# Stick breaking: tiles that several sums over later keys share are added on VectorE before the products with ones

## What was changed

For block 0, the query columns of block 2 need the spans of key blocks 1 and 2, and those of block 3 need key blocks 1, 2 and 3; for block 1, the columns of block 3 need key blocks 2 and 3. Before, each of these tiles went through a product with ones of its own. Now VectorE adds them first into a new buffer `tails` of 3 x 128 columns, and one product with ones takes the sum. Per head, 1280 columns of products with ones become 768, in five matmuls in place of six; the products with `suffix` stay. TensorE issues all four of those first, with the one product of block 2 that needs no addition, then waits for `tails`, then does blocks 1 and 0. VectorE has three additions of 128x128 more per head, placed between the semaphore `soft` and the mask on the logits.

```
-    with phase(nc, *EXTRA, ..., "logged", "soft", "cum_mm", ...) as (block, sems):
+    with phase(nc, *EXTRA, ..., "logged", "soft", "tails", "cum_mm", ...) as (block, sems):
...
                 for j in range(4):
                     bank, c = cum[j]
-                    mm = pe.matmul(banks[bank][:, c:c + width[j]], suffix, span(soft, h, j), start=True, stop=(j == 3))
-                    for later in range(j + 1, 4):
-                        off = c + (later - j) * P
-                        mm = pe.matmul(banks[bank][:, off:off + width[later]], core.ones[:, :], span(soft, h, later),
-                                       start=False, stop=(later == 3))
+                    pe.matmul(banks[bank][:, c:c + width[j]], suffix, span(soft, h, j), start=True, stop=(j == 3))
+                    if j == 2:
+                        pe.matmul(banks[bank][:, c + P:c + 2 * P], core.ones[:, :], span(soft, h, 3), start=False, stop=True)
+                pe.wait_ge(sems["tails"], h + 1)
+                for j in (1, 0):
+                    bank, c = cum[j]
+                    tail = (tails[:, P:3 * P], tails[:, 0:P])[j]
+                    pe.matmul(banks[bank][:, c + P:c + 2 * P], core.ones[:, :], span(soft, h, j + 1)[:, 0:P], start=False, stop=False)
+                    mm = pe.matmul(banks[bank][:, c + 2 * P:c + width[j]], core.ones[:, :], tail, start=False, stop=True)
                 mm.then_inc(sems["cum_mm"], 1)
...
                 own.tell(sems["soft"])
+                two, three = span(soft, h, 2), span(soft, h, 3)
+                own(dve.tensor_tensor(tails[:, 0:P], two[:, P:2 * P], three, ALU.add))
+                own(dve.tensor_tensor(tails[:, P:2 * P], span(soft, h, 1)[:, P:2 * P], two[:, 0:P], ALU.add))
+                own.settle()
+                own(dve.tensor_tensor(tails[:, 2 * P:3 * P], span(soft, h, 1)[:, 2 * P:3 * P], tails[:, 0:P], ALU.add))
+                own.tell(sems["tails"])
```

More of the change, by code:

```diff
@@ L2945, in stick_breaking @@
     cum, rel_banks = [(4, 0), (5, 0), (6, 0), (6, 256)], (0, 1, 2, 6)
-    rel, score = b["rel"], b["score"]
+    rel, score, tails = b["rel"], b["score"], b["tails"]
     qi, ki = p[:, tl["idx_q"], :], p[:, tl["idx_k"], :]
@@ L2955, in z_bank @@
         return banks[(0, 1, 2, 1)[j]][:, at:at + width[j]]
-    with phase(nc, *EXTRA, "rel_mm", "rel_out", "weighted", "z_mm", "z_out", "logged", "soft", "cum_mm", "less", "weights", "pv_mm", "y_out", "own", "own_act") as (block, sems):
+    with phase(nc, *EXTRA, "rel_mm", "rel_out", "weighted", "z_mm", "z_out", "logged", "soft", "tails", "cum_mm", "less", "weights", "pv_mm", "y_out", "own", "own_act") as (block, sems):
         @block.sync
@@ L3193, in block2_layer @@
                 core.wh = core.extra_high
-                with nc.sbuf_tensor(f"rel{layer}", [P, 4, T], F32) as b["rel"], nc.sbuf_tensor(f"stick_low{layer}", [P, 2, KD * P], F32R) as core.wl:
+                with nc.sbuf_tensor(f"rel{layer}", [P, 4, T], F32) as b["rel"], nc.sbuf_tensor(f"stick_low{layer}", [P, 2, KD * P], F32R) as core.wl, \
+                        nc.sbuf_tensor(f"tails{layer}", [P, 3 * P], F32) as b["tails"]:
                     stick_breaking(nc, core, b, p, Extra(
```

## The program it belongs to

```
def _stick_breaking_attention(q, k, v):
    ...
        z = jnp.einsum('bqhd,bshd->bhqs', q_blk, k).astype(jnp.float32) * scale
        strict = (s_pos[None, :] < t[:, None])[None, None]
        log_keep = jnp.where(strict, jax.nn.log_sigmoid(-z), 0.0)
        later = lax.cumsum(log_keep, axis=3, reverse=True) - log_keep
        a = jnp.where(strict, jnp.exp(jax.nn.log_sigmoid(z) + later), 0.0).astype(v.dtype)
        return jnp.einsum('bhqs,bshd->bqhd', a, v)
```

## Where the time went without the edit

| what | value |
|---|---|
| median of three runs | 3438.2 us |
| profiled execution, its own time | 3437.32 us |
| its span in the trace | 3435.5 us |
| TensorE busy (matmul) | 3327.2 us, 97% |
| VectorE busy | 1893.3 us, 55% |
| ScalarE busy | 1437.7 us, 42% |
| products with ones in one head of the first layer, as rows: six records of block 0, four of block 1, two of block 2 | 1.46, 0.82, 0.38 us |
| four products of 128x128 with the strict mask on VectorE, per head | 0.90 us |

### One profiled run, no edit

One profiled execution on the slowest core, in us unless ns is written; L12 is line 12 of the kernel. 1 busy time (PEld: TensorE's weight loads), 2 busy tenths in 40 slices (PEclk: granted clock), 3 DMA queues, 4 the chain that ended last, 5 costly groups with the idle time before them and its releaser, 6 DMA issues. The chain is left out here.

```text
span 3435.5 us, 53886 instructions
## 1 busy us (share of the span) xinstructions
PE 3327.2 (97%) x21860; PEld 2600.8 (76%) x21860; DVE 1893.3 (55%) x3265; ACT 1437.7 (42%) x2357; POOL 58.5 (2%) x44
## 2 busy tenths in 40 slices
PE   8999999999999999999999999999899999999998
PEld 6777688888877876887888878666587787566686
DVE  6645644677556446446774462367555632476455
ACT  6423423444255225334443233555543343655532
POOL 0010000000000100000000000000000000000000
PEclk9999999999999999999999999999999999999999
DMA  4224232323232223422223253022153432121341
GB/s 159 91 72 162 113 111 78 107 95 103 100 126 89 78 88 136 153 98 86 98 92 112 98 175 115 35 82 73 45 189 102 145 127 111 53 76 54 134 140 68
DMA packets 106821, 357.91 MB, mean 104 GB/s; under 512 B 12576, under 2 KB 12960, under 8 KB 103776
## 3 DMA queue, kind: packets, MB, share of 16 engines
q1 hardware_dynamic: 106592, 354.72, 30.4%
HBM read 309.98 MB, written 38.80 MB: 102 GB/s over the span
## 5 line engine op out<-in xcount | busy, mean ns | idle before, releaser
L224 PE MATMUL banks<-h_high,weights_high 128*128 128x512 f32 x2464 | 995.2, 404 | 35.4 <-DVE weights_low L245 26.5
L225 PE MATMUL banks<-h_low,weights_high 128*128 128x512 f32 x2464 | 971.0, 394 | 0.0
L226 PE MATMUL banks<-h_high,weights_low 128*128 128x512 f32 x2464 | 969.6, 393 | 0.0
L224 PEld LDWEIGHTS banks<-h_high,weights_high 128*128 128x128 f32 x2464 | 467.4, 190 | 149.2 <-DVE weights_low L245 27.8
L226 PEld LDWEIGHTS banks<-h_high,weights_low 128*128 128x128 f32 x2464 | 467.2, 190 | 102.9
L225 PEld LDWEIGHTS banks<-h_low,weights_high 128*128 128x128 f32 x2464 | 468.0, 190 | 97.9 <-issue 3.3
L217 DVE TENSOR_TENSOR weights_low<-ring,weights_high 128x1024 fp32r<-128x1024 f32 x134 | 167.2, 1248 | 306.4 <-ACT weights_high L212 305.4
L1694 ACT CAST weights_high<-ring 128x1024 fp32r<-128x1024 f32 (+2 forms) x124 | 141.0, 1137 | 463.0 <-PE banks L226 460.4
L1742 DVE TENSOR_TENSOR weights_low<-ring,weights_high 128x1024 fp32r<-128x1024 f32 (+2 forms) x124 | 164.6, 1327 | 299.2 <-ACT weights_high L1694 299.0
L212 ACT CAST weights_high<-ring 128x1024 fp32r<-128x1024 f32 x134 | 140.8, 1051 | 368.8 <-PE banks L226 363.8
L1870 ACT CAST weights_high<-ring 128x1024 fp32r<-128x1024 f32 (+1 forms) x116 | 132.9, 1145 | 333.4 <-PE banks L226 333.4
(11 more groups left out here) (456 smaller groups left out, 5025.9 us busy)
## 6 DMA issues: line engine op xcount, KB each, us to landing
ring<-in_in SPq DMA_DIRECT2D x136, 512.0 KB, 3.8
ring<-in_up SPq DMA_DIRECT2D x88, 512.0 KB, 3.2
ring<-in_gates SPq DMA_DIRECT2D x72, 512.0 KB, 3.5
x<-in_gates SPq DMA_DIRECT2D x58, 512.0 KB, 4.1
ring<-in_down SPq DMA_DIRECT2D x32, 704.0 KB, 4.1
ring<-in_out SPq DMA_DIRECT2D x32, 512.0 KB, 3.3
ring<-in_branch SPq DMA_DIRECT2D x16, 768.0 KB, 4.4
stored<-g_spill SPq DMA_DIRECT2D x16, 768.0 KB, 4.6
```

Source lines behind the costliest of these rows:

```text
L224: pe.matmul(bank, core.wh[:, half, w], high, start=start, stop=False)
L225: pe.matmul(bank, core.wh[:, half, w], low, start=False, stop=False)
L226: return pe.matmul(bank, core.wl[:, half, w], high, start=False, stop=stop)
```

## Expected

TensorE sets the pace for most of each head, but ScalarE's chain limits the gain: 0 + 0.5 + 0.5 + 0.87 = 1.9 us per layer, 3.7 us for two. 3438.2 - 3.7 = 3434.5 us, range 3431.6 to 3437.2.

## On the chip

The edit hardly moved the run time (-0.21%).

The changed kernel took 3430.49 us (median of 16 runs, 3426.74 to 3436.43); the kernel before, timed beside it in 16 runs, 3438.15 us (3434.06 to 3443.44). The medians are 7.7 us apart; the ratio is 0.9979 with a 95% interval of 0.9971 to 0.9987, which makes it 7.2 us less (4.5 to 10.0). Timed a second time, in 11 runs beside 33 of the kernel before, the same program gave 3432.88 against 3436.45 us, ratio 0.9988 (0.9979 to 0.9997), by the ratio 4.1 us less. The prediction was 3434.5 us.

What follows compares the result with a forecast made beforehand.

Steps and rivals of the forecast that it cites:

- TensorE time freed per head: Products with ones: dropping 512 of 1280 columns at 1.69 ns frees 0.87 us per head, 6.9 us over eight heads.
- ScalarE takes back part of it: Before products with values: ScalarE's unbroken chain limits gains in heads 0 to 3 to 0, 0.5, 0.5 and 0.87 us.
- Additions free on VectorE: Three new adds cost an estimated 0.9 us; VectorE idles some 5 us there, so no wait for them was expected.
- Gaps that lower the clock: New TensorE gaps ahead of products with values make its clock fall; six falls give about 3455 us; slower: 0.04.
- From the stage to the total: Whole kernel: 1.9 us per layer, 3.7 us for two, taken from 3438.2 us gives 3434.5 us, 0.11% less.

## Looking back

### Why the prediction was right in the stage and wrong in the total

**The main cause.** Taking 512 of 1280 columns of products with ones from each head shortened the stick-breaking stage by 1.76 us in the first layer and 1.73 us in the second (59.49 to 57.73 and 57.76 us, from the first sums to the next stage), 3.49 us in all. With the additions on VectorE kept but the old products put back, the stage took 59.47 us and the kernel 3436.29 us, ratio 1.0000 (0.9991 to 1.0009) to the kernel before: the gain comes from the products with ones, and not from the additions, the buffer or the semaphore.

**TensorE time freed per head: right.** 0.87 us was forecast from 1.69 ns a column. From its first sums to its first product with values head 3, where nothing else binds, gained 0.85 us, and with one cast of ScalarE moved out of the way heads 1 and 2 gained 0.85 and 0.86 us; over the eight heads that kernel's stages are 7.0 us shorter than before, where 6.9 us were to be freed.

**ScalarE takes back part of it: right.** The forecast gave 0, 0.5, 0.5 and 0.87 us to heads 0 to 3; 0.01, 0.44, 0.40 and 0.85 us came through, because the exponential of the weights stands in heads 0 to 2 at the end of a ScalarE chain that follows the logits of the next head and not the sums, and ends no earlier. TensorE now idles 1.49, 0.34 and 0.39 us for it. Head 1 gained less than its slack of 0.58 us, which left out the hand-over: in the changed kernel its products with values start 0.15 us after that exponential ends (2217.46 to 2217.61). With one cast of ScalarE moved behind that exponential the stage lost a further 1.75 and 1.78 us. The Trainium skill, page ScalarE: Activation LUTs, section "What ACT_TABLE_LOAD costs", gives a table load as about 1283 ns; the trace has 1.28 us, and three such loads lie in the chain of head 0. The Trainium skill's page adds a drain of about 1380 ns for each switch to another table set; here the exponential starts at 2200.08, 1.30 us after the start of the load before it, and the load starts as the cast ends, so no drain is seen in this chain.

**Additions free on VectorE: right.** They take 0.96 us a head; with them and the old products in place VectorE still idled 4.87 us ahead of the sums of head 2, and in the changed kernel the trace shows no wait of TensorE for them.

**Gaps that lower the clock: did not happen in the stage.** The strongest rival said that the new gaps on TensorE would make its clock fall. From the sums of each layer to the end of the stage the granted clock was 1.00 in the changed kernel, gaps of 1.49 us included. The longer gap at the start of the stage, which the forecast had as its model, was followed by half clock in the changed kernel too: after 2.68 us idle, products of 512 columns started 0.43 us apart from 2189.02 on, and 0.23 us apart later. That the gap is the cause is not shown.

**From the stage to the total: this step failed.** The prediction took 3.7 us from the median of three runs and treated the rest of the program, some 3316 us of the span (3435.5 less twice 59.49), as fixed, with a range down to 3431.6 us and only 0.09 for a gain of over 0.2%; the first timing gave 3430.49 us, by the ratio 7.2 us less than before.

The rest is not fixed, and its own spread between executions is the term that the prediction put at nothing. The kernel before had medians of 3438.15, 3436.45 and 3433.89 us in series of 16, 33 and 11 runs, and the changed one 3430.49 and 3432.88 us in series of 16 and 11, the second of them inside the range. TensorE runs at full or at half clock, and at which places it is at half differs from one execution to the next. Before it reaches any changed instruction, three traces with the old products came to the stage at 2178.2, 2173.8 and 2178.2 us, and three with the new ones at 2172.9, 2179.3 and 2176.6 us: 6.4 us between two traces of one and the same changed program, and no sign that either program is ahead. Their clock records add up to 58.0, 47.8 and 58.0 us of half clock ahead of the stage with the old products and to 47.8, 61.4 and 54.6 us with the new ones. Half of that taken off the arrival leaves 2148.6 to 2149.9 us in all six: the clock accounts for the 5.3 us by which the first trace of the changed kernel came earlier to the stage than the first trace of the kernel before. In the window from 2080 to 2092 us the granted clock was 1.00 in one trace of each program and 0.72 in the other.

The Trainium skill, page TensorE: Matmul & The Clock Gate, section "What's actually happening", says that the activity window by which the clock is switched between 1.2 and 2.4 GHz runs on freely and does not start anew with the kernel, so that one kernel shows different numbers of slow matmuls from run to run. The repeated traces agree in what they can show: 47.8 and 61.4 us at the lower level ahead of the stage in two executions of the changed program.

The spans follow the clock. Of the 27 executions of the changed kernel, the three granted 0.985 had spans of 3424.8 to 3428.0 us, the seven granted 0.982 of 3430.8 to 3434.6 us. Multiplying each execution's span by its own granted clock takes this out, roughly: the mean is 3376.3 us for 44 executions of the kernel before and 3372.7 us for the 27 of the changed one, 3.6 us less (standard error 0.5 us), about what the stage shows. The two timings of the changed kernel, 2.4 us apart in their medians, come to 3372.3 and 3373.3 us. With the old products put back beside the additions it is 3377.0 us, and with ScalarE's cast moved 3369.5 us, 6.8 us less than before, where the stage shows 119.0 - 112.0 = 7.0 us.

**What stays open.** The first timing's interval (4.5 to 10.0 us less) lies above the stage's 3.5 us, the second's (1.0 to 7.2 us less) holds it. The clocks of the runs of the kernel before in the first timing were not recorded, only that of its profiled execution, so that the clock explains the excess there is argued from the other runs and not shown for those. A small effect of the earlier start on where later slow stretches fall is not excluded. The cast was moved in the changed kernel only; what the move would bring to the kernel before, where only head 0 waited for ScalarE, was not measured.

### What to carry to other kernels

Before counting on freed TensorE time, look for another engine's chain that runs beside the freed work and does not depend on it: the gain is the smaller of the time freed and the slack that this chain leaves, less the hand-over, head by head. Where a change gives 0.1% of a long program, read it from the start-to-start times of its stage, which here repeated within 0.04 us, and not from one comparison of medians; and let the range around a total hold the spread that the same program shows by itself. Once the new wait is named, a single instruction moved out of the chain can be worth as much as the change: here one cast moved brought another 3.5 us in the stage.

### What the runs showed of the hardware that was not expected

Two executions of one program came to the same instruction 6.4 us apart after 2.17 ms, by half-clock stretches that lay at other places in each: 0.66 or 0.83 granted over the same 20 us, 0.72 or 1.00 over the same 12 us. And not every idle gap on TensorE costs clock: after gaps of 1.49 us the granted clock of the stage stayed at 1.00, while the gap of 2.68 us at its start was followed by half clock.
